# Conformer gated unit projected in all four chunks for each block of tokens, in an eight-core inference step

**Profile.** How to read it: one execution, slowest core, us unless ns; L and a number is a source line. 1 busy time by engine, 2 the same in 40 slices (tenths; PEclk the granted TensorE clock), 3 DMA queues, 4 the chain that set the end, 5 groups by cost and what they waited for, 6 DMA issues and landing times.

```text
span 2798.2 us, 40031 instructions; the slowest of 8 cores (2782.1 to 2798.2 us)
## 1 busy us (share of the span) xinstructions
PE 2503.5 (89%) x13592; PEld 1241.0 (44%) x13592; DVE 1143.7 (41%) x1793; ACT 1386.1 (50%) x1922; POOL 180.2 (6%) x253
## 2 busy tenths in 40 slices
PE   2599999799999999946668999999997999999995
PEld 1155555355555555523333333333333555555552
DVE  2311253634300541065565556666646452024204
ACT  2711164645312551154558999999965562133112
POOL 1000000001000000031230000000000000000100
PEclk9599999788999999978889999999998999999998
DMA  9245013278833463353200000000132564246532
GB/s 203 93 91 80 12 24 53 79 177 159 172 56 67 102 162 55 63 124 85 72 25 14 1 1 1 1 1 1 31 83 76 149 146 97 52 75 154 106 61 105
DMA packets 63906, 217.48 MB, mean 78 GB/s; under 512 B 6112, under 2 KB 31040, under 8 KB 58592
## 3 DMA queue, kind: packets, MB, share of 16 engines
q0 software_dynamic: 32080, 109.56, 23.7%
q1 hardware_dynamic: 31632, 105.37, 11.2%
HBM read 277.69 MB, written 43.06 MB: 115 GB/s over the span
## 4 chain that ended last, share of the span: by engine, by line
PE 77%; DVE 9%; issue 4%; DMA 4%; ACT 4%; POOL 1%; SPq 0%; DVEq 0%; ACTq 0%; POOLq 0%
PE psum L613 27%; PE psum L634 13%; PE psum L891 10%; PE psum L909 8%; PE psum L680 5%; PE psum L587 3%; PE psum L664 3%; PE psum L719 2%; DVE ntmp L1295 2%; PE psum L531 2%; DVE xblk L1298 2%; DVE ntmp L1615 1%; PE psum L729 1%; DVE ntmp L1325 1%; DMA awb<-ada_w 1%
## 5 line engine op out<-in xcount | busy, mean ns | idle before, releaser
L613 PE MATMUL psum<-HB,wgu 128*128 128x512 bf16 (+1 forms) x4224 | 785.4, 348 | 0.0
L1269 ACT ACTIVATE pT<-psum 128x1024 bf16<-128x1024 f32 (+1 forms) x608 | 560.2, 999 | 32.5 <-PE psum L891 27.3
L613 PEld LDWEIGHTS psum<-HB,wgu 128*128 128x128 bf16 x4224 | 415.8, 99 | 358.1 <-issue 42.1
L1383 DVE TENSOR_TENSOR actb<-psum,tmpf 128x512 bf16<-128x512 f32 (+1 forms) x264 | 158.7, 602 | 681.7 <-PE psum L613 617.7
L1054 ACT ACTIVATE tmpf<-psum 128x512 f32<-128x512 f32 (+1 forms) x264 | 138.1, 524 | 425.7 <-PE psum L613 425.4
L1615 DVE RECIPROCAL ntmp<-psum 64x512 f32<-64x512 f32 x80 | 268.4, 3355 | 159.0 <-PE psum L909 158.2
L634 PE MATMUL psum<-actb,wdb 128*128 128x512 bf16 (+1 forms) x1716 | 310.2, 344 | 0.0
L634 PEld LDWEIGHTS psum<-actb,wdb 128*128 128x128 bf16 x1716 | 167.9, 98 | 141.2
L1063 ACT ACTIVATE HB<-psum 128x512 bf16<-128x512 f32 (+1 forms) x96 | 50.5, 526 | 320.9 <-PE psum L634 320.9
L1295 DVE SCALAR_TENSOR_TENSOR ntmp<-HB,Gcoef,nrs 128x512 f32<-128x512 bf16 (+1 forms) x168 | 112.6, 670 | 225.8 <-ACT nrs L976 198.2
L891 PE MATMUL psum<-HB,KM 96*128 96x512 bf16 (+1 forms) x608 | 176.9, 371 | 5.6 <-issue 3.9
(11 more groups left out here) (208 smaller groups left out, 2332.6 us busy)
## 6 DMA issues: line engine op xcount, KB each, us to landing
wgu<-wgu POOLq DMA_DIRECT2D x88, 512.0 KB, 6.6
x_scr<-xblk SPq DMA_DIRECT2D x12, 2048.0 KB, 8.7
xblk<-x_scr SPq DMA_DIRECT2D x12, 2048.0 KB, 11.5
wdb<-wdn POOLq DMA_DIRECT2D x26, 704.0 KB, 7.1
xblk<-x SPq DMA_DIRECT2D x8, 2048.0 KB, 10.1
awb<-ada_w POOLq DMA_DIRECT2D x24, 512.0 KB, 14.3
awbx<-ada_w POOLq DMA_DIRECT2D x24, 512.0 KB, 11.5
x_scr<-xblk SPq DMA_DIRECT2D x6, 1024.0 KB, 10.6
```

The source lines that it names most:

```text
L613: i = pe.matmul(ps[b][:, :n], wgu[s][:, kc, half * 128:(half + 1) * 128], HB[gi][:, kc, lt:lt + n], start=(kc == 0), stop=(kc == 7))
L1269: act.activation(pT[u % 4][:, :, :n], psum[:, b:b + 2, :n], AF.Exp, scale=0.125 if HEADS[j][0] == "g" else 96.0 ** -0.5).then_inc(*pe_x.in ...
L1383: dve.tensor_tensor(actb[:, hc, lt:lt + n], ps[bk.of[("u", l, hc, gt)]][:, :n], tmpf[t_i % 4][:, :n], ALU.mult).then_inc(*hid.inc((l, hc, ...
```

**Old kernel.**

| what | value |
|---|---|
| time, median of 3 runs | 2796.47 us (lowest 2794.57) |
| profiled execution, its own time | 2799.74 us |
| its span, slowest core | 2798.2 us (cores 2782.1 to 2798.2) |
| TensorE matmuls busy | 2503.5 us, 89% of the span |
| ScalarE busy | 1386.1 us, 50% |
| VectorE busy | 1143.7 us, 41% |
| chain of waits, by engine | PE 77%, DVE 9%, issue 4%, DMA 4%, ACT 4% |
| chain of waits, gated projection (L664) | 3% |
| chain of waits, convolution of width 31 (L680) | 5% |

**Reference program.**

```python
hs = _modulate(_rmsnorm(xs, norm_pre[l, 0]), ms[:, 0], ms[:, 1])
...
u = h @ w_in                                            # 1024 -> 2560
gate_b, gate_c, xa = ...
ub = u[..., 3 * SC_WIDTH:] + cf_b_in
ya = gate_b * _depthwise_conv(gate_c * xa, sc_w)        # width 3
z = ub[..., :CF_WIDTH] * jax.nn.sigmoid(ub[..., CF_WIDTH:])
z = _depthwise_conv(z, cf_dw_w) + cf_dw_b               # width 31
z = jax.nn.silu(_layernorm(z, cf_ln_g, cf_ln_b))
return jnp.concatenate([ya, z], axis=-1) @ w_out + b_out
```

**Patch.** For each block of tokens all four chunks are projected and gated in turn, into four padded buffers; then the four convolutions follow one another. The diagonal weights stand in two buffers, `dg` and `dgo`, and the twelve taps of the convolution of width 3 are made once into `dg`. The projection weights of all four chunks are loaded ahead into `cw1`. The first eight modulation pieces have a buffer each; the later sixteen use four of them in turn and ride in the convolutions.

```diff
     o = F0
     cat0 = sb("cat0", [128, 8, NT], BF16, at=o); o += 8 * NT * 2
-
-    awb0 = [sb("awb%d" % i, [128, 8, 256], BF16, at=F0 + i * 4096) for i in range(5)]
-    wout0 = sb("wout0", [128, 8, D], BF16, at=o); o += 16384
-    zpad = sb("zpad", [128, 2624], BF16, at=o)
+    wout0 = sb("wout0", [128, 8, D], BF16, at=o)
+
+    awb0 = [sb("awb%d" % i, [128, 8, 256], BF16, at=(o if i < 4 else F0 + 20480 - 16384) + i * 4096) for i in range(8)]
+    o += 16384
+
+    zpad = [sb("zpad%d" % i, [128, 2624], BF16, at=F0 + (i - 1) * 5248 if i else o) for i in range(4)]
     ppad = sb("ppad", [128, 2624], BF16, at=o); o += 5248
-    dg = sb("dg", [128, 34, 128], BF16, at=o); o += 34 * 256
+
+    dg = sb("dg", [128, 31, 128], BF16, at=o); o += 34 * 256
+    dgo = sb("dgo", [128, 31, 128], BF16, at=S0)
+    cw1 = [sb("cw1_%d" % i, [128, 8, 256], BF16, at=o + i * 4096 if i < 3 else NSW0) for i in range(4)]
     wst = [sb("wst%d" % i, [128, 8, 384], BF16, at=o + i * 6144) for i in range(2)]; o += 2 * 6144
...
+    def ada_slot(ng):
+        return ng if ng < 8 else ng % 4
...
-            w, ld = (awb0[ng % 5], aw_ld[ng % 5]) if l == 0 else (awb1[ng % 4], aw1_ld[ng % 4])
-            b = ba.take(("ada", l, ng), mod_ok, (l, ng, 1))
-            for u in ba.free:
+            w, ld = (awb0[ada_slot(ng)], aw_ld[ada_slot(ng)]) if l == 0 else (awb1[ng % 4], aw1_ld[ng % 4])
+            bank = ba if l else bn
+            b = bank.take(("ada", l, ng), mod_ok, (l, ng, 1))
+            for u in bank.free:
...
         last = len(CONV_BLOCKS) - 1
-        for ci in range(4):
-            pe.wait_ge(*wst_ld[ci % 2].at(ci))
-            for bi, (gt, grp, lt, n, v) in enumerate(CONV_BLOCKS):
-                if ci == 0:
-                    side.drain(bi + 1)
-                    pe.wait_ge(*nh.at((h_key(0, 0, gt), 7)))
+        for bi, (gt, grp, lt, n, v) in enumerate(CONV_BLOCKS):
+            side.drain(bi + 1)
+            pe.wait_ge(*nh.at((h_key(0, 0, gt), 7)))
+            for ci in range(4):
+                if bi == 0:
+                    pe.wait_ge(*cw1_ld[ci].at(0))
                 for half, who in ((0, "a"), (1, "s")):
                     b = bk.take((who, ci, bi), zg, (ci, bi))
                     for u in bk.free:
                         pe.wait_ge(*u[0].at(u[1]))
                     for kc in range(8):
-                        i = pe.matmul(ps[b][:, :n], wst[ci % 2][:, kc, half * 128:(half + 1) * 128],
+                        i = pe.matmul(ps[b][:, :n], cw1[ci][:, kc, half * 128:(half + 1) * 128],
                                       HB[grp][:, kc, lt:lt + n], start=(kc == 0), stop=(kc == 7))
                     i.then_inc(*cin.inc((who, ci, bi)))
-                if ci:
                     side.tick()
-            if ci == 0:
-                for ng in range(8, 24):
-                    side.push(ada(0, ng), 2, 1)
+        for ng in range(8, 24):
+            side.push(ada(0, ng), 1, 1)
+        for ci in range(4):
             pe.wait_ge(*dgs.at(("dw", ci)))
             for bi, (gt, grp, lt, n, v) in enumerate(CONV_BLOCKS):
-                pe.wait_ge(*zg.at((ci, min(bi + 1, last))))
+                pe.wait_ge(*zg.at((ci, last)))
                 b = bk.take(("dw", ci, bi), dwv, (ci, bi))
                 for u in bk.free:
                     pe.wait_ge(*u[0].at(u[1]))
                 p0 = PADS31[bi] - 15
                 for j in range(31):
-                    i = pe.matmul(ps[b][:, :n], dg[:, j, :], zpad[:, p0 + j:p0 + j + n], start=(j == 0), stop=(j == 30))
+                    i = pe.matmul(ps[b][:, :n], (dg, dgo)[ci % 2][:, j, :], zpad[ci][:, p0 + j:p0 + j + n],
+                                  start=(j == 0), stop=(j == 30))
                 i.then_inc(*dwm.inc((ci, bi)))
                 side.tick()
...
-                        i = pe.matmul(ps[b][:, :n], dg[:, 31 + j, :], ppad[:, p0 + j:p0 + j + n], start=(j == 0), stop=(j == 2))
+                        i = pe.matmul(ps[b][:, :n], dg[:, 3 * ci + j, :], ppad[:, p0 + j:p0 + j + n], start=(j == 0), stop=(j == 2))
...
         last = len(CONV_BLOCKS) - 1
+        for bi, (gt, grp, lt, n, v) in enumerate(CONV_BLOCKS):
+            side.drain(bi + 1)
+            for ci in range(4):
+                side.tick()
+                if bi:
+                    act.wait_ge(*zg.at((ci, bi - 1)))
+                act.wait_ge(*cin.at(("s", ci, bi)))
+                act.activation(tmpf[ci][:, :n], ps[bk.of[("s", ci, bi)]][:, :n], AF.Sigmoid, bias=cv("cfbin", 4 + ci), scale=1.0
+                               ).then_inc(*cact.inc(("s", ci, bi)))
+                side.tick()
+        for ng in range(8, 24):
+            side.push(idle(2), 1, 1)
         for ci in range(4):
-            for bi, (gt, grp, lt, n, v) in enumerate(CONV_BLOCKS):
-                if ci == 0:
-                    side.drain(bi + 1)
-                k = ci * 6 + bi
-                if k >= 4:
-                    act.wait_ge(*zg.at(((k - 4) // 6, (k - 4) % 6)))
-                act.wait_ge(*cin.at(("s", ci, bi)))
-                act.activation(tmpf[k % 4][:, :n], ps[bk.of[("s", ci, bi)]][:, :n], AF.Sigmoid, bias=cv("cfbin", 4 + ci), scale=1.0
-                               ).then_inc(*cact.inc(("s", ci, bi)))
-                if ci:
-                    side.tick()
-            if ci == 0:
-                for ng in range(8, 24):
-                    side.push(idle(2), 2, 1)
...
-        dve.memset(zpad[:], 0.0).then_inc(*pad0.inc("z"))
+        for ci in range(4):
...
+        def taps(ci):
+            for j in range(31):
+                dve.tensor_scalar((dg, dgo)[ci % 2][:, j, :], ident_b[:], cv("dww", j * 4 + ci), None, ALU.mult
+                                  ).then_inc(*dgs.inc(("dw", ci)))
...
         last = len(CONV_BLOCKS) - 1
+        for bi, (gt, grp, lt, n, v) in enumerate(CONV_BLOCKS):
+            side.drain(bi + 1)
+            for ci in range(4):
+                side.tick()
+                dve.wait_ge(*cact.at(("s", ci, bi)))
+                dve.scalar_tensor_tensor(zpad[ci][:, PADS31[bi]:PADS31[bi] + n], ps[bk.of[("a", ci, bi)]][:, :n], cv("cfbin", ci),
+                                         tmpf[ci][:, :n], ALU.add, ALU.mult).then_inc(*zg.inc((ci, bi)))
+                side.tick()
+            if bi == 0:
+                taps(0)
+            elif bi == 1:
+                taps(1)
+        for ng in range(8, 24):
+            side.push(ada(0, ng), 1, 1)
         for ci in range(4):
-            if ci:
-                dve.wait_ge(*dwm.at((ci - 1, last)))
-            for j in range(31):
-                dve.tensor_scalar(dg[:, j, :], ident_b[:], cv("dww", j * 4 + ci), None, ALU.mult).then_inc(*dgs.inc(("dw", ci)))
-            for bi, (gt, grp, lt, n, v) in enumerate(CONV_BLOCKS):
-                if ci == 0:
-                    side.drain(bi + 1)
-                k = ci * 6 + bi
-                dve.wait_ge(*cact.at(("s", ci, bi)))
-                dve.scalar_tensor_tensor(zpad[:, PADS31[bi]:PADS31[bi] + n], ps[bk.of[("a", ci, bi)]][:, :n], cv("cfbin", ci),
-                                         tmpf[k % 4][:, :n], ALU.add, ALU.mult).then_inc(*zg.inc((ci, bi)))
-                if ci:
-                    side.tick()
-            if ci == 0:
-                for ng in range(8, 24):
-                    side.push(ada(0, ng), 2, 1)
             for bi in range(last + 1):
                 side.tick()
+
+            if ci < 3:
+                dve.wait_ge(*dwm.at((ci, last)))
+            if ci < 2:
+                taps(ci + 2)
+            elif ci == 2:
+                for j in range(12):
+                    dve.tensor_scalar(dg[:, j, :], ident_b[:], cv("scw", j % 3 * 4 + j // 3), None, ALU.mult).then_inc(*dgs.inc(("sc", j // 3)))
...
         def ada0(ng):
-            if ng >= 5:
-                pool.wait_ge(*ada_mm.at((0, ng - 5)))
-            pool.dma_start(out=awb0[ng % 5][:], in_=ada_w_d[0, ng]).then_inc(*aw_ld[ng % 5].inc(ng, 16))
+            if ng >= 8:
+
+                pool.wait_ge(*ada_mm.at((0, ng - 4 if ng >= 12 else ng - 8)))
+            pool.dma_start(out=awb0[ada_slot(ng)][:], in_=ada_w_d[0, ng]).then_inc(*aw_ld[ada_slot(ng)].inc(ng, 16))
         for ng in range(8):
             ada0(ng)
-        pool.dma_start(out=wst[0][:, :, 0:256], in_=cw1_d[0]).then_inc(*wst_ld[0].inc(0, 16))
-        pool.dma_start(out=wst[1][:, :, 0:256], in_=cw1_d[1]).then_inc(*wst_ld[1].inc(1, 16))
-        for ng in range(8, 16):
+        for ci in range(4):
+            pool.dma_start(out=cw1[ci][:], in_=cw1_d[ci]).then_inc(*cw1_ld[ci].inc(0, 16))
+        for ng in range(8, 12):
             ada0(ng)
-        pool.wait_ge(*cin.at(("s", 0, last)))
-        pool.dma_start(out=wst[0][:, :, 0:256], in_=cw1_d[2]).then_inc(*wst_ld[0].inc(2, 16))
-        for ng in range(16, 22):
+        pool.wait_ge(*cin.at(("s", 3, last)))
+        for ci in range(2):
+            pool.dma_start(out=wst[ci % 2][:], in_=cw2_d[ci]).then_inc(*wst_ld[ci % 2].inc(ci, 16))
```

(30 more changed lines are left out.)

**Forecast.** The prediction took the input stage as bound by loading and norming x, the later stretch by TensorE. 53 us leave, the stage grows 14, an earlier start saves 2: about 41 us less, 2755 us expected, between 2742 and 2778.

**After the run.** Faster: a run takes 1.4% less time than it did.

| | before | after |
|---|---|---|
| time, fastest run | 2794.57 us | 2756.62 us |
| time, median (before: the three runs shown above) | 2796.47 us | 2757.89 us |
| ratio after / before | | 0.9864, 95% interval 0.9835 to 0.9893 |
| profiled execution, its span | 2799.74 us, 2798.2 us | 2758.72 us, 2757.2 us |
| spans of the eight cores | 2782.1 to 2798.2 us | 2743.3 to 2757.2 us |

What follows compares the result with a forecast made beforehand.

Steps and rivals of the forecast that it cites:

- 53 us leave the full stretch: After the input stage, where TensorE is full: three chunks' gated projections, 17.7 us each, leave the path, 53 us less.
- the stage starts about 2 us earlier: Start of the input stage: eight buffers for the modulation pieces may start it a few us earlier, counted as 2 us.
- the stage grows by 14 us: First gated projection to first convolution: 81 us before, estimated 95 us after, 14 us more.
- the price of the projections: Input stage: four chunks of projections at full clock, 4 x 17.7 = 71 us.
- waits remain in the stage: Input stage: waits for x blocks of 11.00 us, ScalarE and VectorE order, and 5.1 us of taps twice; no total given.
- the clock would rise: Input stage: projections priced at full clock, 3.5 us per block and chunk against 5.99 us in the slow stretch.
- The rival: Input stage: clock stays low and waits add up, 135 us or 54 more, kernel 2804 us; no separate chance given.
- The total: Whole kernel: 2755 us expected, between 2742 and 2778; chance of staying within 2% put at 0.90.
- the -41 forecast: Whole kernel, net of the terms: 53 - 14 + 2 = about 41 us less.

**Why the prediction was close, and which of its terms was too small.**

The main cause of the measured gain: three of the four gated projections, 53 us at full clock, left a stretch in which TensorE had almost no idle time, and went into the input stage (from the first gated projection to the first convolution), where it waited 39.3 of 79 us for norms. The stretch of the convolutions became 53.1 us shorter (193.9 to 140.8 us, medians of eight cores) and the stage 23.0 us longer. With this order undone, so that only the first chunk is projected in the stage, and the buffers, pads, taps (diagonal weights) made ahead and later modulation pieces of the change kept, the kernel took 0.9999 of the time before, with an interval of 0.9988 to 1.0010; those other parts alone bring nothing that could be measured.

Point by point:

- That 53 us leave the full stretch was read from the projections' 85.0 us in all less 32 us for the chunk at the low clock. Right: 53.1 us measured, and 53.8 us for the three chunks where they stood in one stretch again, 1.56 us of it a wait.
- That the stage starts about 2 us earlier with eight piece buffers: right, 2.1 us.
- That the stage grows by 14 us, from 81 to 95: too small, it grew by 23.0 us, from 78.9 to 101.9. This is the term that failed, and the step in it that failed most is the price of the projections: 71 us for four chunks, at full clock, in a stage that was still to hold waits. They took 76.0 us by the median of eight cores (78.2 on the slowest), beside a granted clock of 0.77 to 0.91 from 80 to 140 us. That is 5 of the 9 us that were missed. About 2 more are the stage before, taken as 81 us and measured as 78.9. The last 2 are norm sums and waits, for which 95 - 71 = 24 us were left and 101.9 - 76.0 = 26 us were needed.
- That waits remain in the stage: right in kind. The prediction named them (x blocks of 11 us for want of a free buffer, one order on ScalarE for norms and gates, taps of 5.1 us twice on VectorE) but did not add them up, so it is partly luck that 24 us came so near. A buffer for the third block of x took 10.2 us off the stage, taps made before it 6.0 us, both together 17.7 us; with both the stage was 84.2 us, of which 74.1 us were projections (median of eight cores).
- That the clock would rise: right in direction, too far in size, as 71 us is the price at full clock. The rival, that the clock stays at its lower level and the time is 2804 us, did not come: the granted clock in the stage was 0.77 to 0.91 from 80 to 140 us, where it had been 0.58 to 0.59.
- The total, 2755 us and within 2%, came out as 2757.9 us and -1.36%. Part of that closeness is luck. The terms that the change touches add up to -32.2 us at the end of the convolutions, not to the -41 forecast; the rest up to the 38 us of the ratio lies within its interval of 8 us and in a later stage whose code did not change.

Why the third block held the stage up so long: VectorE was done with block 0 at 58.9 us, only then was its buffer free, and the load took 14.32 us where the same load had taken 11.00. All of it now runs beside converting loads (f32 in memory, bf16 on the chip): the weights of all four chunks stand ahead of four modulation pieces in that queue and landed by 57.0 us, and the pieces followed from 60.9 to 76.2 us, where before the last piece near this load had landed at 66.2. During the load itself that queue moved 1.39 MB, against 0.46 MB before. The Trainium skill, page "DMA: Bandwidth & Descriptors", section "Queues, rings and completion order", says that each DMA engine goes round-robin between the queues that it has work for; the longer load beside a busier queue agrees with that, but no run here changed the traffic alone. While it waited, ScalarE had the first squares of block 2 (the third block) ahead of the gates of block 0 in its one order, and TensorE the sums of block 2 ahead of chunk 3 of block 0, which besides needs the PSUM banks that those gates free. The Trainium skill, page "PSUM — Partial Sum Buffer", section "Engine vs sequencer instructions", says that ScalarE's and VectorE's queues are strictly first in, first out; the trace agrees: ScalarE ran nothing for 12.3 us before those squares, although the matmuls of the first gate had been issued by 66 us.

What stays open: whether another order of the gates and the norms' steps would have saved as much as the buffer was not tried, and the savings of the buffer and of the taps are shown in the stage but not in the kernel's time, where the intervals overlap.

**What to carry to other kernels.**

When work moves from a full stretch of an engine into a stage where it idles, the gain is what the full stretch loses, and the price is read from the stage alone: sum its waits in the trace (here 39.3 us, of which 19.9 stayed waits), and ask of each wait whether the new work can really run in it. Steps that ride ahead in one engine's order, such as squares that need a load, stop the new work behind them; a buffer more for that load and work of a side engine done before the stage begins add up when the waits are in series, as 10.2 and 6.0 us made 17.7 us here. As long as such waits stay, price the moved work above its time at full clock: 71 us became 76.0 here.

**What the runs showed of the hardware that was not expected.**

The granted clock rose with the work that filled the stage. In the three windows from 80 to 140 us it was 0.59, 0.59 and 0.58 in the kernel before and 0.77, 0.91 and 0.83 after. With everything of the change kept but only one chunk projected in the stage it was 0.59, 0.59 and 0.75, and with the taps made earlier and a third x buffer 0.83, 1.00 and 1.00. So filling the idle time gave back part of the price: the projections of all four chunks took 85.0 us before, 78.2 after, and 74.8 with taps and buffer, on the slowest cores.
